# A hybrid attention layer: the output projection in two halves of its contraction, all units as block products, the last two units of a visit interleaved

## What was changed

All eight units become block products, 168 matmuls for each 256 columns and full contraction where there were 177. The contraction is done in two halves: sixteen visits of four units, the first eight over units 0 to 3 and the next eight over units 4 to 7. The first eight store their partial result, with x in it, in a DRAM buffer `y_s`; the next eight load it in place of x. The seven products of a visit rotate over the eight PSUM banks. GpSimd makes the three derived weight blocks. In the last two units of a visit, TensorE does four products of the one and four of the other, and then the remaining three in turns.

The core of the diff:

```diff
-NUNIT = KT // 2
-NBLOCK = 5
-NVISIT = D // (2 * P)
-NOUT = NVISIT * NUNIT
+NPAIR = KT // 2
+OPV = NPAIR // 2
+NCOL = D // (2 * P)
+NVISIT = 2 * NCOL
+NOUT = NVISIT * OPV
...
+        def out_bank(visit, p):
+
+            return (7 * visit + p) % 8
...
         @block.gpsimd
...
+            for c in range(NOUT):
+                parts = z[c % ZRING]
+                t1, w22, w21, t2, t4 = (parts[:, i, :] for i in (0, 3, 4, 5, 6))
+                pool.wait_ge(w_loaded[c % ZRING], z_landed(c))
+                steps.did(g.tensor_tensor(parts[:, 0:3:2, :], parts[:, 2:4, :], parts[:, 1:3, :], ALU.subtract))
+                steps.settle()
+                steps.did(g.tensor_tensor(t2, w22, t1, ALU.subtract))
+                steps.settle()
+                g.tensor_tensor(t4, w21, t2, ALU.subtract).then_inc(z_made, 1)
...
         @block.scalar
...
             def z_high(c):
-                n = 7 if unit(c) < NBLOCK else 4
-                act.wait_ge(z_made, blocks_to(c)) if n == 7 else act.wait_ge(w_loaded[c % ZRING], z_landed(c))
+                act.wait_ge(z_made, gate_blocks_to(CH_MEM - 1) + c + 1)
                 act.wait_ge(w_used, CH_OUT + c - HRING + 1)
-                a.activation(flat(z_hi[c % HRING][:, 0:n, :]), flat(z[c % ZRING][:, 0:n, :]), ACT.Copy).then_inc(hi_ready, 1)
+                a.activation(flat(z_hi[c % HRING][:]), flat(z[c % ZRING][:]), ACT.Copy).then_inc(hi_ready, 1)
...
             for c in range(NOUT):
-                visit = c // NUNIT
+                visit = c // OPV
                 if 2 <= c + 1 < NOUT:
                     z_high(c + 1)
...
-                if c % NUNIT == 6:
-                    act.wait_ge(summed, out_summed(visit) + 1)
+                if c % OPV == OPV - 1:
+                    act.wait_ge(o_summed, 6 * visit + 1)
                     wait(act, x_added, visit)
-                    a.activation(part_a[:], ps[:, P1, :], ACT.Copy).then_inc(p1_kept, 1)
+                    a.activation(part_a[:], ps[:, out_bank(visit, P1), :], ACT.Copy).then_inc(p1_kept, 1)
...
         @block.vector
...
+            def first_sums(visit):
                 dve.wait_ge(p1_kept, NGV + visit + 1)
...
                 dve.wait_ge(xq_moved[0], xq_in(visit))
+                drain(visit, xq[:, 0, :], P1, xq[:, 0, :])
+                drain(visit, part_a[:], P6, part_a[:])
+
+            def second_sums(visit):
+
+                at_ = NDRAIN * visit
+                dve.wait_ge(o_drained, at_ + D_P6)
+                drain(visit, part_b[:], P5, part_a[:])
+                drain(visit, part_a[:], P7, part_a[:])
+                dve.wait_ge(o_drained, at_ + D_P5)
                 dve.wait_ge(xq_moved[1], xq_in(visit))
                 steps.did(v.tensor_tensor(xq[:, 1, :], part_b[:], xq[:, 1, :], ALU.add))
+                drain(visit, part_b[:], P7, part_b[:])
...
             for c in range(NOUT):
-                visit, u = c // NUNIT, c % NUNIT
...
+                visit, i = divmod(c, OPV)
+                if i == OPV - 1:
+                    first_sums(visit)
+                    second_sums(visit)
                 if 2 <= c + 1 < NOUT:
                     z_low(c + 1)
...
+                if i == OPV - 1:
+                    third_sums(visit)
+                if i == 0 and visit >= 1:
+                    last_sums(visit - 1)
...
         @block.tensor
...
+            order = (P1, P6, P5, P7, P2, P3, P4)
...
+            def operands(c):
+
+                pe.wait_ge(lo_ready, CH_OUT + c + 1)
+                if c // OPV % NCOL == 0:
+                    pe.wait_ge(left_lo_made, 2 * unit(c) + 2)
...
             for c in range(NOUT):
...
+                if c % OPV == OPV - 1:
+                    continue
+                operands(c)
...
+                elif c % OPV < OPV - 2:
+                    for p in order:
+                        bank_free(c, p)
                         ins = product(c, p)
                 else:
...
+                    for p in order[:4]:
+                        product(c, p)
+                    operands(c + 1)
+                    for p in order[:4]:
+                        product(c + 1, p)
+                    for p in order[4:]:
+                        ins = product(c, p)
+                        if p == P4:
+                            ins.then_inc(w_used, 1)
+                        ins = product(c + 1, p)
                 ins.then_inc(w_used, 1)
```

More of the change, by code:

```diff
@@ L84 @@
 RIGHT = {P1: 0, P2: 1, P3: 2, P7: 3, P5: 4, P6: 5, P4: 6}
+ZPART = {P5: 0, P1: 1, P7: 2, P3: 3, P2: 4, P6: 5, P4: 6}
 RAW = 3
@@ L297, in layer @@
         assert gy_at <= top_at
[L298 to L303, removed]
+        left_at = (
+            (WRAW + 8192, WRAW + 16384, WRAW + 22528),
+            (top_at, R0, top_at + 8192),
+            (R0 + 6144, R0 + 14336, R0 + 20480),
+            (R0 + 26624, R0 + 34816, R0 + 40960),
+            (R0 + 47104, RT + 15360, R0 + 55296),
+            (RS, RS + 8192, RS + 14336),
+            (WRAW + 8192, WRAW + 16384, (RT + 4096, RT + 6144, small_at + 5120)),
+            (top_at, R0, WRAW + 22528),
+        )
+        assert RT + 16384 == small_at
+        left_first = [at(f"left_first{u}", [P, 4, HALF], F32R, left_at[u][0]) for u in range(NPAIR)]
+        left_second = [at(f"left_second{u}", [P, 3, HALF], F32R, left_at[u][1]) for u in range(NPAIR)]
+        left_sum = [at(f"left_sum{u}", [P, 3, HALF], F32, left_at[u][2]) if u != 6 else None for u in range(NPAIR)]
+        left_sumlo = [at(f"left_sumlo{u}", [P, 3, HALF], F32R, left_at[u][2]) if u != 6 else None for u in range(NPAIR)]
+        left_s = [[t[:, i, :] for i in range(3)] if t else [at(f"left_s6_{i}", [P, HALF], F32, left_at[6][2][i])[:]
+                                                            for i in range(3)] for t in left_sum]
+        left_slo = [[t[:, i, :] for i in range(3)] if t else [at(f"left_slo6_{i}", [P, HALF], F32R, left_at[6][2][i])[:]
+                                                              for i in range(3)] for t in left_sumlo]
         assert top_at + 14336 <= nc.sbuf_usable_end
-        plain_at = [RT + 12288, RS, small_at + 3584, RS + 4096, RT, RT + 4096]
-        plain_hi = [at(f"plain_hi{k}", [P, SEQ], F32R, plain_at[k]) for k in range(KT - 2 * NBLOCK)]
-        z_at = (WRAW, WRAW + 3584, small_at)
+        z_at = (WRAW, WRAW + 3584, RT + 11776)
         z = [at(f"z{i}", [P, 7, P], F32, z_at[i]) for i in range(ZRING)]
@@ L331, in layer @@
         kr_s = scratch("kr_s", [P, SEQ])
+        y_s = scratch("y_s", [KT, P, SEQ])
         w_loaded = [sem(f"w_loaded{i}") for i in range(RAW)]
@@ L384, in layer @@
         sums_made, left_hi_made, left_lo_made = sem("sums_made"), sem("left_hi_made"), sem("left_lo_made")
-        plain_hi_made, plain_lo_made = sem("plain_hi_made"), sem("plain_lo_made")
+        o_summed, o_drained = sem("o_summed"), sem("o_drained")
         x_added = sem("x_added")
@@ L432, in gate_stores @@
             return 16 * (2 + v)
-        def blocks_to(c):
-            return gate_blocks_to(CH_MEM - 1) + NBLOCK * (c // NUNIT) + sum(u < NBLOCK for u in ORDER[:c % NUNIT + 1])
         def z_landed(c):
@@ L444, in xq_in, with drained_to @@
             return 32 * visit + 16
[L446 to L452, removed]
         def unit(c):
-            return ORDER[c % NUNIT]
+            return c // OPV // NCOL * OPV + c % OPV
+        D_P1, D_P6, D_P5, D_P7, D_P7_AGAIN, D_P2, D_P3, D_XQ3, D_P4 = range(1, 10)
+        NDRAIN = D_P4
+        FREED = {P1: D_P1, P6: D_P6, P5: D_P5, P7: D_P7_AGAIN, P2: D_P2, P3: D_P3, P4: D_P4}
+        STORED = (D_P2, D_P3, D_P4, D_XQ3)
+        def drained_to(visit, p):
+            return NDRAIN * visit + FREED[p]
+        def out_bank(visit, p):
+            return (7 * visit + p) % 8
         SPLIT_TILES = TT - 3
@@ L575, in load_z, with load_xq, store_y @@
                 sp.wait_ge(w_used, CH_OUT + c - ZRING + 1)
-                if c % ZRING == 2:
-                    sp.wait_ge(M.gated, TT)
-                sp.dma_start(z[c % ZRING][:, 0:4, :], io["w_out"][c // NUNIT * NUNIT + unit(c)]).then_inc(w_loaded[c % ZRING], 16)
+                if c == 2:
+                    sp.wait_ge(B.pv, len(BSTEPS))
+                sp.dma_start(z[c % ZRING][:, 1:5, :], io["w_out"][c // OPV % NCOL * NPAIR + unit(c)]).then_inc(w_loaded[c % ZRING], 16)
             def quad(a, visit, q):
-                return a[2 * visit + q % 2, :, q // 2 * HALF:(q // 2 + 1) * HALF]
-            def load_xq(visit):
-                for q in range(4):
+                return a[2 * (visit % NCOL) + q % 2, :, q // 2 * HALF:(q // 2 + 1) * HALF]
+            def load_xq(visit, quads):
+                for q in quads:
                     wait(sp, xq_moved[q], 32 * visit)
[L587 to L592, removed]
+                    sp.dma_start(xq[:, q, :], quad(io["xT"] if visit < NCOL else y_s, visit, q)).then_inc(xq_moved[q], 16)
+            def store_y(visit, quads):
+                for q in quads:
```

(256 more changed lines are left out.)

5 lines of the change are left out of this document (removed).

## The program it belongs to

```python
h = rms_norm(x, g_in)                              # x is 1024 x 2048, fp32
proj = h @ w_in                                    # queries, keys, values, gates of three head groups
out_a = swa_sink_attention(qa, ka, va, a_sinks) * silu(a_gate)
out_b = mla_attention(qb_nope, qb_rope, kb_nope, kb_rope, vb) * silu(b_gate)
out_m = memory_cross_attention(qm, km, vm) * silu(m_gate)
mixed = concatenate([out_a, out_b, out_m], axis=-1)     # 1024 x 2048
return x + mixed @ w_o                             # w_o is 2048 x 2048: the part that is changed
```

## The kernel as it stood

| what | value |
|---|---|
| median of 3 runs | 1459.55 us (1459.16 to 1460.32) |
| the profiled execution's own time | 1462.88 us |
| its span in the profile | 1461.1 us |
| TensorE busy (matmuls) | 1432.9 us, 98% |
| VectorE, ScalarE, GpSimd busy | 799.7, 509.6, 115.3 us |
| chain that ended last, by engine | TensorE 86%, VectorE 6%, ScalarE 5% |

### Its profile

How to read it: one execution, slowest core, us unless ns; L and a number is a source line. 1 busy time by engine, 2 the same in 40 slices (tenths; PEclk the granted TensorE clock), 3 DMA queues, 4 the chain that set the end, 5 groups by cost and what they waited for, 6 DMA issues and landing times.

```text
span 1461.1 us, 18232 instructions
## 1 busy us (share of the span) xinstructions
PE 1432.9 (98%) x7098; PEld 1186.6 (81%) x7098; DVE 799.7 (55%) x1337; ACT 509.6 (35%) x922; POOL 115.3 (8%) x108
## 2 busy tenths in 40 slices
PE   9999999999999999999999999889999999999999
PEld 7888888888888877888888887657888788888887
DVE  3333241352524646555556868897788845555454
ACT  4550210303113232222225545895658411111111
POOL 1011000200201010000011033110000000000000
PEclk9999999999999999999999999899999999999999
DMA  9521231112132221222228522551012233333223
GB/s 350 238 94 58 101 115 43 43 62 96 44 114 73 79 87 51 80 80 86 80 83 315 176 82 63 134 149 47 1 51 66 79 109 108 111 113 97 91 84 119
DMA packets 57271, 147.97 MB, mean 101 GB/s; under 512 B 6480, under 2 KB 10576, under 8 KB 55920
## 3 DMA queue, kind: packets, MB, share of 16 engines
q1 hardware_dynamic: 46240, 102.26, 22.2%
q0 software_dynamic: 10816, 44.73, 8.5%
q10 hardware_dynamic: 144, 0.02, 0.0%
HBM read 118.14 MB, written 28.84 MB: 101 GB/s over the span
## 4 chain that ended last, share of the span: by engine, by line
PE 86%; DVE 6%; ACT 5%; issue 2%; DMA 0%; POOL 0%; ACTq 0%; DVEq 0%
PE ps L1936 25%; PE ps L1937 25%; PE ps L1938 25%; PE ps L2226 2%; ACT a_p L1002 2%; PE ps L2187 2%; PE ps L2207 1%; PE ps L2193 1%; ACT b_pT L1021 1%; DVE ss L1618 0%; PE ps L2232 0%; PE ps L2190 0%; DVE mixed_lo L1787 0%; DVE g_x L1359 0%; DVE z_lo L1810 0%
## 5 line engine op out<-in xcount | busy, mean ns | idle before, releaser
L747 ACT ACTIVATE w_hi<-w_raw 128x1024 fp32r<-128x1024 f32 (+2 forms) x97 | 89.8, 926 | 461.5 <-PE ps L1938 427.7
L1936 PE MATMUL ps<-w_hi,h_hi 128*128 128x512 f32 x640 | 249.0, 389 | 0.8 <-DVE h_lo L1184 0.8
L1938 PE MATMUL ps<-w_hi,h_lo 128*128 128x512 f32 x640 | 249.0, 389 | 0.0
L1937 PE MATMUL ps<-w_lo,h_hi 128*128 128x512 f32 x640 | 249.0, 389 | 0.0
L1166 DVE TENSOR_TENSOR w_lo<-w_raw,w_hi 128x1024 fp32r<-128x1024 f32 x47 | 57.6, 1226 | 281.7 <-ACT w_hi L747 281.6
L1936 PE MATMUL ps<-h_hi,w_hi 128*128 128x512 f32 x416 | 162.4, 390 | 0.5 <-DVE w_rlo L1158 0.5
L1937 PE MATMUL ps<-h_lo,w_hi 128*128 128x512 f32 x416 | 161.9, 389 | 0.0
L1936 PEld LDWEIGHTS ps<-w_hi,h_hi 128*128 128x128 f32 x640 | 120.2, 188 | 25.9 <-DVE w_lo L1175 1.0
L1937 PEld LDWEIGHTS ps<-w_lo,h_hi 128*128 128x128 f32 x640 | 120.2, 188 | 24.9
L1938 PEld LDWEIGHTS ps<-w_hi,h_lo 128*128 128x128 f32 x640 | 120.2, 188 | 24.8
L1083 ACT ACTIVATE z_hi<-z 128x896 fp32r<-128x896 f32 (+1 forms) x64 | 53.2, 832 | 246.5 <-PE ps L1938 201.5
(11 more groups left out here) (338 smaller groups left out, 2640.9 us busy)
## 6 DMA issues: line engine op xcount, KB each, us to landing
w_raw<-in_w SPq DMA_DIRECT2D x65, 512.0 KB, 3.5
z<-in_w_out SPq DMA_DIRECT2D x64, 256.0 KB, 2.6
w_raw<-in_w_gate SPq DMA_DIRECT2D x48, 256.0 KB, 2.7
x_nat<-in_x POOLq DMA_DIRECT2D x8, 1024.0 KB, 7.4
gate_s<-gy POOLq DMA_DIRECT2D x32, 256.0 KB, 2.7
xq<-in_xT SPq DMA_DIRECT2D x32, 256.0 KB, 4.8
out_y<-xq SPq DMA_DIRECT2D x32, 256.0 KB, 3.5
x_raw<-in_xT SPq DMA_DIRECT2D x7, 1024.0 KB, 16.9
```

The lines of the kernel that those rows point to most:

```text
L747: a.activation(w_hi[:, n % SPLIT, 0:wide], w_raw[:, n % RAW, 0:wide], ACT.Copy).then_inc(hi_ready, 1)
L1936: mm(out, a_hi, b_hi, start=start, stop=False)
L1937: mm(out, a_hi, b_lo, start=False, stop=False)
L1938: return mm(out, a_lo, b_hi, start=False, stop=stop)
```

## On the chip

Run time went up by 8.1%.

| what | before | after |
|---|---|---|
| median | 1459.93 us (4 runs) | 1577.26 us (4 runs, 1575.55 to 1581.77) |
| ratio to before | | 1.0806, 95% interval 1.0785 to 1.0828 |
| profiled execution: own time, span | 1462.88, 1461.1 us | 1575.6, 1573.4 us |
| matmuls | 7098 | 7026 |
| mean granted clock of TensorE | 0.996 | 0.967 |

A forecast was written before the change was run, and what follows sets the result against it. TensorE's gapless matmuls were taken to set the output projection's end. From 1459.6 us, less 16.3 for matmuls removed, plus 87 for gaps and 38 for clock, it forecast 1568 us, range 1522 to 1598.

The forecast's parts named there:

- 72 matmuls less, 16.3 us: Output projection: 9 of 177 matmuls go for each of eight column blocks, at 0.227 us each, saving 16.3 us.
- A gap of 5.8 us at fifteen visit ends, 87 us: Visit ends: TensorE waits for z_hi, P1's copy, six additions and z_lo, about 6.5 us less 0.68 hidden; 87 us in all.
- The clock falls in each gap and costs 2.5 us, 38 us in all: TensorE's clock likely falls to 0.50 in each gap, returning some 5 us after restart; 38 us lost in all.
- Time beside the matmuls for the partial result and GpSimd's subtractions: Output projection: the partial result's stores and loads and GpSimd's three subtractions fit beside the matmuls, adding no time.
- The predicted way to the other side: Visit ends: P1's copy gets ahead of z_hi's wait, only the 16 us remain, about 1445 us; chance of faster 0.03.

## Afterwards

### Why the prediction was right

The main cause is a chain at the end of each visit (256 output columns, four units of the contraction) that the interleaving and ScalarE's order make together. Because the last two units finish their products in turns, the first of them frees its z_hi buffer (the high part of a unit's weights) only one product, 0.68 us, before the visit's end. ScalarE asks for the next unit's z_hi first and copies P1, a product that is complete some 6 us before the visit's end, after it; VectorE's program puts six additions that wait for the copy ahead of z_lo (the low part), without which TensorE can't start. TensorE stood still for 5.75 to 6.10 us at each of fifteen visit ends, 88.9 us. With the copy of P1 moved ahead of z_hi, and nothing else changed, the kernel took 1485.2 us in place of 1577.3: 92 of the 117 us that were lost. With the interleaving alone undone it took 1506.8 us.

Point by point:

- **72 matmuls less, 16.3 us.** The count fell by 72 as said. Whether they were worth 16.3 us can be tested with the copy moved ahead, where little else was lost: 33.1 us of waits, 3.7 us for 23 starts that are 0.16 us later than the idle shows, and 2.9 us of clock, less 16.3 and the 1.2 us of such waits before, are 22.2 us. The median times differ by 25.6 us. Of the 3.4 us between them about 2.5 lie in the first matmul behind each of the 23 waits: the second starts 0.34 us after it in place of 0.23. (The profiled spans differ by 22.1 us, but that agreement is chance: the clock had fallen to 0.50 in an earlier stage of the profiled execution before, which was some 3 us longer than its median.)
- **A gap of 5.8 us at fifteen visit ends, 87 us.** Measured 5.9 on average, 88.9 us. The prediction added the operations' durations in the order of the two queues, and each was as long as in the trace of the kernel before, but for one of the six additions, up to 0.98 us in place of 0.68.
- **The clock falls in each gap and costs 2.5 us, 38 us in all.** The price rested on a clock that returns some 5 us after the restart, which was a guess. The clock fell in all fifteen gaps, and the shortfall stands for some 4.3 us at half clock behind each; about 2.0 us each, 30 us, were lost. With the gaps filled by matmuls of no use, the granted clock stayed at 1.00 at every visit's end and the time fell by 24.5 us (one execution) although the work grew. The Trainium skill, in TensorE: Matmul & The Clock Gate, section HAM oscillation, describes a kernel where each batch of matmuls behind a wait starts at the half rate, and that price is paid at every wait; the trace agrees, fifteen falls to 0.50 for fifteen gaps.
- **Time beside the matmuls for the partial result and GpSimd's subtractions.** For the partial result no run contradicts this: no engine's list of waits names its loads or stores. For GpSimd it was too kind. Seven waits, 7.5 us, stand in front of a visit's last unit, where ScalarE's z_hi waits for GpSimd. At six of them the three subtractions took 2.5 to 4.5 us in place of 1.8; at the seventh (0.89 us) they took 1.8 us, and it was the load of the weights ahead of them that took 4.3 us in place of 2.7, for a reason that no run shows. These seven waits are the largest part of the miss, 1577.3 us against 1568. The clock went the other way, 30 us in place of 38, so that the sum came as near as it did partly because errors cancel.

The predicted way to the other side, the copy getting ahead of z_hi's wait, was put at 1445 us. With the copy put there the kernel took 1485 us: a chain of z_hi and z_lo, 1.55 us, stays at nearly every visit's end, as the buffers of z_hi are still freed one product before it, and eight waits for weights, 7.6 us, stay too. The prediction had left both out of that case. A third buffer for z_hi, 3,584 bytes in each partition, wasn't tried.

### What to carry to other kernels

Before two pieces of work are interleaved, look at what the end of the first one releases: interleaving moves every release to the end of the pair, and all that is queued behind a wait for it moves along, whether it needs it or not. An operation that is ready early belongs ahead of one on the same engine whose wait ends late, since it stands still behind that wait, as the copy did here; one such swap was worth 92 us. A gap of TensorE can cost more than its length, since the clock may fall in it and return only after work has resumed.

### What the runs showed of the hardware that was not expected

- GpSimd and VectorE slow each other in some pairs of operations. GpSimd's subtraction of 128x256 took 0.72 us beside VectorE's additions from PSUM, and 2.05 us beside the low part of a left operand, an operation with both inputs in SBUF; the latter case, GpSimd, then VectorE, in the kernel after the change:

```profile
1362.89 2.05 POOL L748 TENSOR_TENSOR z<-z 128x256 f32<-128x256 f32 x1 [9.71 <-DMA z<-in_w_out]
1365.01 1.85 POOL L750 TENSOR_TENSOR z<-z 128x128 f32<-128x128 f32 x1
1366.95 0.46 POOL L752 TENSOR_TENSOR z<-z 128x128 f32<-128x128 f32 x1
```

```profile
1362.06 2.28 DVE L1820 TENSOR_TENSOR mixed_lo<-mixed,left_first 128x2048 fp32r<-128x2048 f32 x1
1364.26 2.29 DVE L1820 TENSOR_TENSOR left_sumlo<-left_sum,left_second 128x1536 fp32r<-128x1536 f32 x1
```

  The three subtractions took 4.5 us here and 1.8 us undisturbed, and the longest of the seven small waits, 2.43 us at 1369.87 us, follows. VectorE pays too: the second operation took 2.29 us beside GpSimd, where the same shape took 1.75 us in the kernel before, and the addition of xq and part_b took 0.95 us at a visit's end with GpSimd at work, in place of 0.68. The Trainium skill, in SBUF — State Buffer, section Who interferes with whom, says that a VectorE instruction with two SBUF inputs contends with GpSimd's reads, and one with a single SBUF input, outside its two-port modes, does not. The trace agrees in both cases.
- The clock fell behind short gaps as well: with the interleaving undone it did after eleven of fifteen waits of 1.67 to 6.09 us, and it cost 18.6 us there, nearly half of what the waits cost themselves. With the copy moved ahead and fourteen waits of 1.55 us at visit ends, it stayed up behind all of these. The length of a wait alone doesn't decide it: with the interleaving undone the clock fell behind a wait of 2.00 us and stayed up behind one of 2.14 us, and in the change it stayed up behind one of 2.43 us.
